# Forget gates kept as rows, one bias table per head, and the memory prepared later, in an fp32 two-block model

## The diff under test

In the forget stage the 8 weight columns become the stationary side, so the gates come out as 8 rows of 256 tokens. VectorE and ScalarE form the log-sigmoid in the GLU's first step, one scan along the row replaces the triangular products, and two small products turn the sums for the query side. GpSimd writes the rows to DRAM, loads them back broadcast to all partitions, and builds one table per head (mask minus key sum plus query sum). Fox attention then uses one fused pass of VectorE (add and row minimum), as the other biased heads do, and the score scale is put into the row factors of q.

The opening has 5 in place of 7 warm-up products, an early ScalarE function ahead of the first real one, and the squares of x after the first weight splits. The row factors are spread in the first `na_qk` chunk. The bias table and the constants load earlier, and the window mask is added by VectorE in two halves. All memory steps are placed between the chunks of the first `mlp_up`, with the memory loaded after `ev_o`.

```diff
     natural("latent", w["ev_w_in"], 1536, 1, ncols=416, dest="latent")
-    p.add("mem_scale", "mem_scale")
     p.add("mla_in", "mla_in")
...
-    p.add("mem_turn", "mem_turn", gain=GAINS["mem"])
-    up("na_qk", w["ev_w_in"], 512, 1, post="copy", dest="na_qk", at=1024, memory=True)
+    up("na_qk", w["ev_w_in"], 512, 1, post="copy", dest="na_qk", at=1024)
...
-    up("mlp_up", w["mlp_w1"][0], 0, FF1 // TCOLS, post="relu2", dest="h")
+    mem_steps = [("mem_scale", dict(t=0)), ("mem_scale", dict(t=1)), ("mem_rows", {})] + [
+        ("mem_turn", dict(blocks=b, gain=GAINS["mem"])) for b in ((0, 1), (2, 3))]
+    done = 0
+    for chunks, step in zip((2, 2, 2, 2, 2, 6), mem_steps + [None]):
+        up("mlp_up", w["mlp_w1"][0], done * TCOLS, chunks, post="relu2", dest="h", at=done * 512)
...
-            for _ in range(7):
+            for _ in range(5):
                 mm(PS[:, 0, :], T[:, 0:P], T[:, 0:512], start=True, stop=True)
...
+            A(ST[:, 60:61], T[:, 0:1], ACT.Square)
...
                     # TensorE, forget stage
-                    for t in range(TT):
-                        for k in range(KD):
-                            f = slice(k * 8, k * 8 + 8)
-                            last = three(PS[:, 2 * pairs[0] + t, 0:8], XN[:, k, 0, t * P:(t + 1) * P],
-                                         XN[:, k, 1, t * P:(t + 1) * P], W_hi[:, slots[0], f],
-                                         W_lo[:, slots[0], f], k == 0, k == KD - 1)
+                    bank = PS[0:8, 2 * pairs[0], :]
+                    for k in range(KD):
+                        f = slice(k * 8, k * 8 + 8)
+                        mm(bank, W_hi[:, slots[0], f], both_halves(XN, k), start=k == 0, stop=False)
+                        last = mm(bank[:, S:], W_lo[:, slots[0], f], XN[:, k, 0, :], start=False,
+                                  stop=k == KD - 1)
...
-                elif kind == "sums":
-                    for q in range(TT):
-                        for t in range(TT):
-                            mm(PS[:, 2 * pairs[0], q * 8:q * 8 + 8],
-                               tri[:, t * S + q * P:t * S + (q + 1) * P],
-                               ls[:, t * 8:t * 8 + 8], start=t == 0, stop=t == TT - 1)
-                    for h in range(8):
-                        for t in range(TT):
-                            last = mm(PS[:, 4 + h // 2, (h % 2) * S:(h % 2 + 1) * S],
-                                      ls[:, t * 8 + h:t * 8 + h + 1].to_broadcast([P, P]),
-                                      tri[:, t * S:(t + 1) * S], start=t == 0, stop=t == TT - 1)
+            def turn_sums():
+                pe.wait_ge(f_sum, 1)
+                for q in range(TT):
+                    last = mm(PS[:, 4, q * 8:q * 8 + 8], f_cum[:, q * P:(q + 1) * P], ident[0:8, 0:8],
+                              start=True, stop=True)
...
                     # VectorE, fox heads
-                        last = V.scalar_tensor_tensor(e["probs"][:, cols[t]], e["scores"][:, cols[t]],
-                                                      e["scale"], ck[:, n_keys],
-                                                      ALU.mult, ALU.subtract)
...
-                        last = V.scalar_tensor_tensor(
-                            e["probs"][:, cols[t]], e["probs"][:, cols[t]], ST[:, col:col + 1],
-                            const("causal")[:, n_keys], ALU.add, ALU.add)
-                        last = V.tensor_reduce(e["mx"][:, t:t + 1], e["probs"][:, cols[t]], AXIS.X,
-                                               ALU.max, negate=True)
+                        add = region(fox_bias_at[e["h"]] + t * P, cols.stop - cols.start)
+                    last = V.tensor_tensor_reduce(
+                        out=e["probs"][:, cols], in0=e["scores"][:, cols], in1=add, scale=-e["masked"],
+                        scalar=FAR, op0=ALU.add, op1=ALU.min, accum_out=e["mx"][:, t:t + 1])
...
                     # VectorE, GLU's first step
+                            dve.wait_ge(f_a, 3)
+                            V.tensor_tensor_scan(f_cum, f_min, f_abs, 0.0, ALU.add, ALU.subtract
+                                                 ).then_inc(f_sum, 1)
...
                     # window mask: GpSimd before, VectorE after
-                    nc.gpsimd.tensor_tensor(view, view, window, ALU.add).then_inc(bias_ready, 1)
+                V.tensor_tensor(view, view, const("window").unsqueeze(1).to_broadcast([P, rows, GRID]),
+                                ALU.add).then_inc(bias_ready, 1)
...
                     # GpSimd, beside the GLU
+                    pool.dma_start(sums_out, f_cum).then_inc(ck_in, 16)
+                    pool.wait_ge(ck_in, 16)
+                    pool.dma_start(region(RB["ck"], 8 * S), sums_out.rearrange("(o h) n -> o (h n)", o=1)
+                                   .to_broadcast([P, 8 * S])).then_inc(ck_in, 16)
...
+                            chain.inc(nc.gpsimd.tensor_tensor(
+                                dst, mask.to_broadcast([P, len(hs), n_keys]), ck, ALU.subtract))
+                    for h in range(8):
+                        for t in range(TT):
+                            dst = region(fox_bias_at[h] + t * P, P * (t + 1))
+                            last = nc.gpsimd.tensor_scalar(dst, dst, ST[:, 32 + t * 8 + h:33 + t * 8 + h],
+                                                           None, ALU.add)
```

## The computation

```python
mem_n = rmsnorm(mem, mem_norm)                       # 256 x 1024, needed first in the second block
kvf = rmsnorm(x, kv_norm) @ w_kvf                    # k, v of 8 heads of 128, and 8 forget columns
f_logit = kvf[..., 2 * FOX_WIDTH:] + b_f
c_sh = jnp.cumsum(jax.nn.log_sigmoid(f_logit), axis=1).transpose(0, 2, 1)
...
logits = einsum(q, k) * dh ** -0.5 + c[q] - c[k]     # forgetting attention
logits = where(causal, logits, NEG_INF_2); p = softmax(logits)
# neighbourhood attention: scores + rpb table, outside a 16-column window masked
```

## Where the time went without the edit

| | |
|---|---|
| time, median of 3 runs | 1897.55 us (1895.66 to 1898.09) |
| the profiled execution | 1895.98 us, span 1894.2 us |
| TensorE busy | 1836.2 us, 97% |
| VectorE, ScalarE, GpSimd busy | 1220.4, 936.0, 276.3 us |
| share of TensorE in the chain that ended last | 91% |

### Its profile

One profiled execution on the slowest core, in us unless ns is written; L12 is line 12 of the kernel. 1 busy time (PEld: TensorE's weight loads), 2 busy tenths in 40 slices (PEclk: granted clock), 3 DMA queues, 4 the chain that ended last, 5 costly groups with the idle time before them and its releaser, 6 DMA issues.

```text
span 1894.2 us, 27815 instructions
## 1 busy us (share of the span) xinstructions
PE 1836.2 (97%) x9809; PEld 1555.7 (82%) x9809; DVE 1220.4 (64%) x1542; ACT 936.0 (49%) x1392; POOL 276.3 (15%) x234
## 2 busy tenths in 40 slices
PE   8799999999999999999999999999999999899998
PEld 6668888888877888888888878888888888678886
DVE  5866655767775665566657756665656656856664
ACT  5355445444356544464545445454544545555453
POOL 2110012211201001210023920012000021010012
PEclk9999999999999999999999999999989999999999
DMA  5515555455421655555555535555535555345553
GB/s 185 186 46 177 178 200 198 172 184 178 178 90 56 197 181 200 190 181 183 186 192 179 198 121 180 188 186 192 166 123 178 196 182 176 111 144 177 178 199 133
DMA packets 214822, 319.46 MB, mean 169 GB/s; under 512 B 5984, under 2 KB 167008, under 8 KB 214496
## 3 DMA queue, kind: packets, MB, share of 16 engines
q1 hardware_dynamic: 213616, 313.45, 49.6%
q0 software_dynamic: 848, 4.85, 0.6%
q10 hardware_dynamic: 288, 0.24, 0.0%
HBM read 317.46 MB, written 1.05 MB: 168 GB/s over the span
## 4 chain that ended last, share of the span: by engine, by line
PE 91%; DVE 5%; ACT 3%; issue 1%; POOL 0%; DVEq 0%; POOLq 0%; ACTq 0%
PE PS L648 26%; PE PS L653 14%; PE PS L654 13%; PE PS L655 13%; PE PS L646 13%; PE PS L642 4%; PE PS L643 2%; PE PS L762 1%; DVE W_lo L1278 1%; PE PS L722 1%; PE PS L780 1%; PE PS L797 1%; ACT U L1102 1%; ACT U L1092 1%; PE PS L906 1%
## 5 line engine op out<-in xcount | busy, mean ns | idle before, releaser
L1278 DVE TENSOR_TENSOR W_lo<-W_raw,W_hi 128x1024 fp32r<-128x1024 f32 x598 | 772.1, 1330 | 284.0 <-ACT W_hi L1018 262.4
L648 PE MATMUL PS<-XN,W_hi 128*128 128x512 f32 x2072 | 738.8, 396 | 0.0
L1018 ACT ACTIVATE W_hi<-W_raw 128x1024 fp32r<-128x1024 f32 x598 | 598.7, 1050 | 171.2 <-PE PS L655 116.8
L646 PE MATMUL PS<-XN,W_lo 128*128 128x256 f32 x2072 | 578.7, 279 | 0.0
L648 PEld LDWEIGHTS PS<-XN,W_hi 128*128 128x128 f32 x2072 | 389.0, 188 | 80.0
L646 PEld LDWEIGHTS PS<-XN,W_lo 128*128 128x128 f32 x2072 | 390.9, 189 | 13.6
L1827 POOL TENSOR_TENSOR SX<-U,SX 128x512 fp32r<-128x512 f32 (+1 forms) x98 | 130.1, 1332 | 1271.2 <-ACT SX L1085 1271.2
L653 PE MATMUL PS<-W_hi,SX 128*128 128x512 f32 x780 | 304.4, 390 | 0.2 <-DVE W_lo L1278 0.2
L654 PE MATMUL PS<-W_lo,SX 128*128 128x512 f32 x780 | 303.5, 389 | 0.0
L655 PE MATMUL PS<-W_hi,SX 128*128 128x512 f32 x780 | 303.3, 389 | 0.0
L1031 ACT ACTIVATE T<-PS 128x512 f32<-128x512 f32 x152 | 91.1, 599 | 426.0 <-PE PS L648 425.9
(11 more groups left out here) (160 smaller groups left out, 1541.2 us busy)
## 6 DMA issues: line engine op xcount, KB each, us to landing
W_raw<-in_ffn_w_gate_up SPq DMA_DIRECT2D x88, 1024.0 KB, 5.1
W_raw<-in_mlp_w SPq DMA_DIRECT2D x64, 1024.0 KB, 5.3
W_raw<-in_ffn_w_down SPq DMA_DIRECT2D x44, 1024.0 KB, 4.9
W_raw<-in_od_w_in SPq DMA_DIRECT2D x36, 1024.0 KB, 4.9
W_raw<-in_a_w_in SPq DMA_DIRECT2D x14, 1024.0 KB, 5.0
W_raw<-in_mem_w_kv SPq DMA_DIRECT2D x8, 1024.0 KB, 5.3
W_raw<-in_w_kvf SPq DMA_DIRECT2D x8, 1024.0 KB, 5.4
W_raw<-in_ev_w_in SPq DMA_DIRECT2D x6, 1024.0 KB, 5.3
```

What stands on the lines that cost most here:

```text
L646: mm(bank[:, S:], wT(W_lo, slot, k, fb), xn[:, k, 0, :], start=False, stop=False)
L648: last = mm(bank, wT(W_hi, slot, k, fb), both, start=False, stop=k == KD - 1)
L1018: A(W_hi[:, slot, halves(h)], W_raw[:, slot, halves(h)], ACT.Copy).then_inc(w_hi, 1)
L1278: V.tensor_tensor(W_lo[:, slot, halves(h)], W_raw[:, slot, halves(h)], W_hi[:, slot, halves(h)], ALU.subtract).then_inc(w_lo, 1)
```

## A guess before measuring

The prediction took TensorE to bound most of the kernel, with the opening and fox attention bound by chains through ScalarE and VectorE. Its terms 9 + 17 + 6 - 2 = 30 gave 1867.5 us, range 1857 to 1878.

## On the chip

The edit saved 1.2% of the run time.

The changed kernel takes 1873.6 us (1871.34 to 1877.47, 4 runs), the kernel before 1896.61 us beside it. The ratio is 0.988, with a 95% interval of 0.9861 to 0.9898. The profiled executions took 1875.29 us (span 1873.5) and 1895.98 us (span 1894.2), so the two traces differ by 20.7 us.

A forecast was written before the change was run, and what follows sets the result against it.

The forecast's parts named there:

- the 17 forecast: Forget and sums: 5 us off forget products, 2 off transposes, 10 off triangular and smaller products and waiting; together 17.
- 0.80 for the transposes: Behind the forget products: transposes took 3.53 us at granted clock 0.80; the clock should hold with larger products, 2 us off.
- forecast 9 us (12 off, 3 given back): Opening: 12 us off; given back, 2 us for memory transposes in mlp_up and 1 us of disturbance; net 9.
- The rotary product on VectorE: Opening: 6.14 us of one tiny VectorE operation, run beside GpSimd's window addition, should go.
- the argument for a slower kernel: GLU and opening: GpSimd's tables and earlier loads make TensorE wait over 30 us, about 1903 us; slower by over 0.2%: 0.02.
- the 12 us counted: Opening: 1.3 + 3.4 + 5.7 us, and 1.6 for the rest, off before the give-back.
- The give-back in the GLU: GLU: GpSimd's table building, some 12 us of work, can hold up VectorE, which feeds the weight splits; 2 us charged.
- Fox attention: forecast 6 us: Fox attention: VectorE passes of 6.0 and 4.9 us fall away, counted as 6 us off.
- TensorE would take over the pace: Fox attention: after 10.9 us less on VectorE, TensorE and ScalarE become the limit.
- the 32 us counted off: Whole kernel: 9 us for opening, 17 for forget and sums, 6 for fox attention, before the 2 us GLU charge.

The follow-up runs named there:

- a fourth trace: The forget, table and fox attention part alone put into the kernel before, opening and memory stages left as before: 1879.3 us, ratio 0.9905.

## Review

### Why the prediction held: the terms that were right, and those mis-sized

The prediction said 1867.5 us in a range of 1857 to 1878; 1873.6 us was measured. The direction and the main mechanism held. The sum of 30 us was too high, since three terms were mis-sized, all three to the same side; the width of the range took this up.

**The main cause is the forget and sums work that left TensorE.** TensorE was the limit there before. The stretch from the first forget product to the GLU's first product fell from 28.1 to 10.3 us, 17.8 us against the 17 forecast. 48 forget products took 7.6 us and now 16 take 2.8. 8.70 us of triangular products and some 1.9 us of smaller ones and waiting are gone. The transposes behind the forget products fell from 3.53 to 1.91 us, because the granted clock held: it was 0.68 over the forget products and 0.50 over the transposes before, and is 1.00 now. The prediction took 0.80 for the transposes, which is the mean of a longer stretch. The memory products behind them fell from 6.9 to 5.8 us for the same reason; no term had them. The forget and fox part put alone into the kernel before made it 18.0 us faster; with the old three-pass attention put back into the changed kernel, the time was still 1877.3 us, some 20 us below the kernel before.

That 17.8 us came so near to 17 is partly luck, as it depends on when the clock falls. The same old stages took 24.9 us in the run with only the opening changed, where the triangular products took 7.15 us and not 8.70; against that trace the gain would be 14.6 us. In all six kernels with the gates as rows the transposes took 1.9 us or less, and in both kernels with the 48 narrow products the clock fell among them. What exactly makes it fall was not tested by itself.

**Opening and memory: forecast 9 us (12 off, 3 given back), the traces show 6.2 (7.9 off, 1.7 back in the first MLP).** Put alone into the kernel before, the part brought 8.5 us by the times, 8.1 by the spans. The rotary product on VectorE fell as forecast: four instructions took 6.9 us beside GpSimd's mask addition and 1.2 us without it. "SBUF — State Buffer" of the Trainium skill, section "Who interferes with whom", says that a VectorE instruction with two SBUF inputs contends with a GpSimd instruction that reads SBUF. By that rule the stall should go with the addition, and this trace agrees. The step that was mis-sized put the cost of moving loads early at nothing in the sum; it stood only in the argument for a slower kernel. The bias table and the constants (2.4 MB) now travel beside the third weight chunk, which took 9.67 us to land while TensorE and ScalarE waited. With these loads moved back, that chunk was split 5.3 us earlier, the first MLP's norm began 4.9 us earlier, and the kernel took 1870.6 us, in a range that overlaps that of the changed kernel. The norm then began 12.8 us earlier than in the kernel before, so the 12 us counted were there to be had.

**The give-back in the GLU: forecast 2 us, measured 4.8.** The mechanism was named, its size was not. GpSimd's table work was put at 12 us and takes 29.5 us: 16 additions of a per-partition value take 1.24 us each on average, and the four large subtractions 9.65 us. Only the subtractions were costly. Beside them a pair of weight splits took 6.17 us in place of 2.36, and TensorE waited 2.73 us; beside the additions a pair took 2.44 to 2.56 us. With the tables only filled with zeros the wait vanished and the GLU went from 128.3 to 125.4 us. The price also depends on which split the subtractions meet: with the same table code the GLU took 126.1 us where only the forget and fox part was changed and 126.6 us with the three attention passes put back, 2.6 and 3.1 us over the kernel before. The remaining 1.9 us of 125.4 over the 123.5 us of before were not separated in full: about 1 us is a wait at the GLU's start, behind three table loads of ScalarE that now stand between the norm and the next weight split; 0.61 us is the turning of the sums. "ScalarE: Activation LUTs" of the Trainium skill, section "What ACT_TABLE_LOAD costs", gives 1283 ns for a load and about 2.66 us with its drain. Here the load is 1283 ns, but each function starts within 0.02 us of the load's end, and all three switches with their functions took 4.95 us, so the measurement decides for 1.28 us each.

**Fox attention: forecast 6 us, measured 2.4 by the traces.** That TensorE would take over the pace was right: a second fused pass per head, 5.6 us more of VectorE work, left the time at 1872.0 us. The step that failed is the size of the term. It was set against the 10.9 us of VectorE work that fell away, and no row of TensorE's idle time stood behind the 6 us. In the first 30 us of the attention TensorE idled for 6.0 us before and still for 3.4 us after, so VectorE's extra passes had held it up by only about 2.6 us there. At like clocks (0.86 in the first 10 us before, 0.85 in the run with the second fused pass) the stage fell from 63.5 to 59.9 us, 3.6 us. The clock took 1.2 us of these back: TensorE idled before the attention of the changed kernel (busy for 1.83 of 4.70 us), the granted clock was 0.50 (1.2 GHz) for the next 3.6 us and 0.61 on average for 3 us more, and the first 10 us came to 0.70. With TensorE as the limit such a stretch counts in the time of the stage.

Terms and measurements side by side: 9 + 17 + 6 - 2 = 30 forecast; 6.2 + 17.8 + 2.4 - 4.8 = 21.6 in the traces, less 1.0 us of drift in unchanged stages, is the 20.7 us between the profiled executions (to rounding). The medians of the times differ by 23.0 us. The case for a slower kernel at about 1903 us asked for waits of over 30 us; set against the 32 us counted off it would have needed some 37. The waits seen were 5.4 us of ScalarE for the third chunk and 3.7 us of TensorE in the GLU.

### What to carry to other kernels

Where TensorE is the limit, look first for products with few output columns: with the few columns made stationary and the tokens streamed, 48 products of 7.6 us became 16 of 2.8 us, and the granted clock held for the work behind them. Before moving a load earlier, look at which load on the chain it will travel beside; here 2.4 MB ahead of time delayed a weight chunk by some 5 us. Work given to GpSimd beside a VectorE-fed TensorE is not free: price it by its own rows, and check the longest VectorE instruction beside each kind of operation. Before VectorE passes are counted as a gain, read how long TensorE idles for them: 10.9 us of passes were worth about 3 us here.

### What was not expected of the hardware

- The stretch at the lower clock falls differently in the same code. The old forget and sums stages took 28.1 and 24.9 us in two kernels that share them. The changed attention took 61.1 us where its first 10 us were granted 0.70, 60.2 us at 0.83, and 59.9 us at 0.85 with more work in it; in a fourth trace the clock fell later in the stage and it took 61.6 us.
- GpSimd took about 1.24 us to add a per-partition value to 128 or 256 columns, where VectorE's multiplications of that form in the attention take 317 ns on average.
- GpSimd's writes of zeros (2.03 and 0.74 us) did not hold VectorE: the splits beside them took 2.35 us a pair. Its four subtractions of two tensors did (6.17 us a pair). Its 16 additions of a per-partition value, which read SBUF too, hardly did (2.44 to 2.56 us a pair against 2.36); why the two kinds differ was not tested.
